# Sample attention with the cached values as the stationary operand

## The chip, the cores and the metric

The kernel runs on one core of a Trainium2 chip. The metric is the device time of one execution in microseconds (us), median of several. TensorE (PE in the rows) multiplies a *stationary* operand, which a weight load (PEld) puts into its array, by a *moving* operand, whose columns then stream through; its clock is granted at one of two levels, 1.2 and 2.4 GHz, which the rows show as 0.50 and 1.00. VectorE is DVE, ScalarE is ACT, and SyncE (SP) issues the DMAs spoken of here.

## The reference, cut to what matters

The program is one step of a decoder layer: projections and attention of 1024 prompt tokens, attention of 8 sample sequences over their caches, a convolution, branches, and a large expert stage that takes more than half of the time. Only the attention of the samples is touched. For each of the 8 sequences, with 8 new tokens and 8 head slots in each of 3 groups:

```python
k_all = jnp.concatenate([buf[:, :, 0], k[:, :, gi]], axis=1)
v_all = jnp.concatenate([buf[:, :, 1], v[:, :, gi]], axis=1)
...
scores = jnp.where(valid[None, :, None, :], scores, NEG_INF)
mx = jnp.max(scores, axis=-1, keepdims=True)
p = jnp.exp(scores - mx)
den = jnp.sum(p, axis=-1, keepdims=True)
out = jnp.einsum('nthj,ntjhc->nthc', p / den, vg)
```

A mask takes the place of the gather, and the three groups lie behind one another in one row of 1176 scores, so that one softmax over the row also combines the groups. All of it is in 32-bit floats.

## The kernel before, in words

`sample_attn` works through 8 blocks `b`, one for each sample sequence, with two buffers `x = b % 2`. A head slot and a token make a row, 64 rows in all; two head slots make a pair `s`, so there are 4 pairs with 16 rows each. Keys and values lie in 9 chunks of 128 cached positions and a last chunk of 24 new ones. The order of the work is written out by hand for each engine:

- TensorE (`block.tensor`): `scores(b)` (L728) is 24 instructions, 4 with 128 moving columns, 12 with 8 and 8 with 512, on 64 stationary columns. `turn_probs(b-1)` (L738 to L741) turns the divided probabilities, `turn(b+1)` (L718) the next queries and keys. `weigh_values(b-1)` (L755, L756) multiplies: for each pair the turned probabilities of its 16 rows (16 stationary columns) by the values (128 moving columns), 9 chunks and the new one, into 16 rows of bank 2. `turn_out(b-2)` (L764) turns that result, copied to `O`, back into columns: 128 stationary columns, 16 moving ones.
- A 32-bit matmul shows as two passes in the trace, each with a weight load of its own: 40 instructions of `weigh_values` are 80 passes.
- VectorE (`block.vector`): `copy_out(b-2)` (L681) moves the 16 rows to `O`; `mask_scores(b)` (L664, L666) adds the mask and takes the maximum; `copy_probs(b-1)` (L676, L677) copies half of the turned probabilities for `weigh_values`; `keep(b-2)` (L688) puts the turned result into `att`; `divide(b)` follows. ScalarE makes the exponential and the other half of the copies.
- SyncE (`block.sync`): the loads are in one queue. `load_keys(0)`, the mask, `load_keys(1)`, `load_values(0)` and `load_values(1)` are issued one behind the other; later ones wait until a buffer is free.

The stage lies between two block ends at which all engines meet: nothing of another stage runs beside it, but for what is still in flight.

Of the kernel before, what the change touches and what calls it, by code (L numbers as in the profile page):

```python
# [16 lines left out]
P = 128  # L17
# [3 lines left out]
DB, DS = 8, 8  # L21
# [5 lines left out]
AW = SLOTS * HD  # L27
# [522 lines left out]
def sample_attn(nc, io, k):  # L550
# [5 lines left out]
    CT = 9  # L556
# [4 lines left out]
    with ExitStack() as c:  # L561
# [11 lines left out]
        mask = sb("smask", [R, W])  # L573
        PTs = sb("PTss", [P, CT + 1, R])
        mx, nm, den, rden = sb("mx", [R, 1]), sb("snm", [R, 1]), sb("sden", [R, 1]), sb("srden", [R, 1])
        O = sb("O", [2 * DS, 2, AW])
        att = sb("att_new", [P, SP, NS])
        ps = c.enter_context(nc.psum_tensor("b_ps", [P, 8, 512], F32))
        S0 = 3 * 512 + 512 - P - NEW
# [4 lines left out]
        st_ready, st_done = sem("st_ready"), sem("st_done")  # L584
        s_ready, sm_ready, p_exp, p_ready = sem("ss_ready"), sem("ssm_ready"), sem("sp_exp"), sem("sp_ready")
        pt_ready, pt_act, pt_dve = sem("spt_ready"), sem("spt_act"), sem("spt_dve")
        pv_done, o_copied, o_turned, o_done = sem("pv_done"), sem("so_copied"), sem("so_turned"), sem("so_done")
        out_sem, consts, q_zero = sem("b_out"), sem("b_consts"), sem("b_q_zero")
        block = c.enter_context(nc.Block())

        @block.sync
        def _(sp):
            def load_keys(b):
                x = b % 2
                if b >= 2:
                    sp.wait_ge(s_ready, b - 1)
                for w in range(2):
                    sp.dma_start(new[:, x, w], io["s_qkv"][w, :, b]).then_inc(keys_in[x], 16)
                sp.dma_start(KT[:, x, :, :P], io["cache_kT"][b][:, :, :P]).then_inc(keys_in[x], 16)
                sp.dma_start(KT[:, x, :, P + NEW:], io["cache_kT"][b][:, :, P:]).then_inc(keys_in[x], 16)  # L600

            def load_values(b):
                x = b % 2
                if b >= 2:
                    sp.wait_ge(pv_done, b - 1)
                sp.dma_start(new[:, x, 2], io["s_qkv"][2, :, b]).then_inc(values_in[x], 16)
                sp.dma_start(V[:, x], io["cache_vS"][b]).then_inc(values_in[x], 16)

            load_keys(0)
            sp.dma_start(mask[:], io["c_mask_sample"]).then_inc(consts, 16)  # L610
            load_keys(1)
            load_values(0)
            load_values(1)
            load_keys(2)
            for b in range(3, DB):
                load_keys(b)
                load_values(b - 1)
            load_values(DB - 1)
            sp.wait_ge(o_done, DB)
            sp.dma_start(io["s_att"].rearrange("s p n -> p s n")[:, :, SEQ:], att[:]).then_inc(out_sem, 16)  # L620
            sp.wait_ge(out_sem, 16)
# [38 lines left out]
        @block.vector  # L660
        def _(dve):
            def mask_scores(b):
                dve.wait_ge(s_ready, b + 1)
                dve.tensor_tensor_reduce(S[:, b % 2], flat[:R, S0:S0 + W], mask[:], SCALE, LOW, ALU.add, ALU.max, mx[:])  # L664
                dve.drain()
                dve.tensor_scalar(nm[:], mx[:], -1.0, None, ALU.mult).then_inc(sm_ready, 1)  # L666

            def divide(b):
                dve.wait_ge(p_exp, b + 1)
                dve.reciprocal(rden[:], den[:])  # L670
                dve.drain()
                dve.tensor_scalar(S[:, b % 2], S[:, b % 2], rden[:], None, ALU.mult).then_inc(p_ready, 1)

            def copy_probs(b):
                dve.wait_ge(pt_ready, b + 1)
                dve.tensor_copy(PTs[:, 5:CT], ps[:, 7, :4 * R].rearrange("p (j r) -> p j r", j=4))  # L676
                dve.tensor_copy(PTs[:NEW, CT], ps[:NEW, 7, 4 * R:5 * R]).then_inc(pt_dve, 1)  # L677

            def copy_out(b):
                dve.wait_ge(pv_done, b + 1)  # L680
                dve.tensor_copy(O[:, b % 2], ps[:2 * DS, 2]).then_inc(o_copied, 1)  # L681

            def keep(b):
                dve.wait_ge(o_turned, b + 1)
                for h in range(2):
                    rng = slice(h * HD, (h + 1) * HD)
                    o = ps[rng, 1, 256:].rearrange("p (s n) -> p s n", n=2 * DS)[:, :SP, h * DS:(h + 1) * DS]
                    m = dve.tensor_copy(att[rng, :, b * DS:(b + 1) * DS], o)  # L688
                m.then_inc(o_done, 1)

            dve.wait_ge(consts, 16)
            mask_scores(0)
            divide(0)
            for b in range(1, DB):
                if b >= 2:
                    copy_out(b - 2)
                mask_scores(b)
                copy_probs(b - 1)
                if b >= 2:
                    keep(b - 2)  # L700
                divide(b)
            copy_out(DB - 2)
            copy_probs(DB - 1)
            keep(DB - 2)
            copy_out(DB - 1)
            keep(DB - 1)

        @block.tensor
        def _(pe):
            ident = k["ident"]  # L710

            def turn(b):
                x = b % 2
                pe.wait_ge(keys_in[x], 64 * (b // 2 + 1))
                for w in range(2):
                    for s in range(SP):
                        at = ((2 * x + w) * SP + s) * NEW
                        m = pe.transpose(ps[:, 0, at:at + NEW], new[:, x, w, s * P:(s + 1) * P], ident[:NEW, :NEW])  # L718
                m.then_inc(st_ready, 1)

            def scores(b):
                pe.wait_ge(st_done, b + 1)
                if b >= 1:
                    pe.wait_ge(sm_ready, b)
                pieces = [(0, 0, P)] + [(g, P + g * DS, DS) for g in range(NG)] + [(1, COL[1], 512), (2, COL[5], 512)]
                for g, at, w in pieces:
                    for s in range(SP):
                        m = pe.matmul(flat[:R, S0 + at:S0 + at + w], QB[:, g, s * 64:(s + 1) * 64],  # L728
                                      KT[:, b % 2, s, at:at + w], start=(s == 0), stop=(s == SP - 1))
                m.then_inc(s_ready, 1)  # L730

            def turn_probs(b):
                x = b % 2
                pe.wait_ge(p_ready, b + 1)
                if b >= 1:
                    pe.wait_ge(pt_act, b)
                    pe.wait_ge(pt_dve, b)
                pe.matmul(ps[:, 6, :R], S[:, x, :P], ident[:R, :R], start=True, stop=True)  # L738
                for j in range(1, CT):
                    pe.transpose(ps[:, 6 + j // 5, (j % 5) * R:(j % 5 + 1) * R], S[:, x, COL[j]:COL[j] + P], ident[:R, :R])  # L740
                pe.transpose(ps[:NEW, 7, 4 * R:5 * R], S[:, x, P:P + NEW], ident[:R, :R]).then_inc(pt_ready, 1)  # L741

            def weigh_values(b):
                x = b % 2
                pe.wait_ge(pt_act, b + 1)
                pe.wait_ge(pt_dve, b + 1)
                pe.wait_ge(values_in[x], 32 * (b // 2 + 1))
                if b >= 1:
                    pe.wait_ge(o_copied, b)
                for s in range(SP):  # L750
                    out = ps[:2 * DS, 2, s * P:(s + 1) * P]
                    rows = slice(s * 2 * DS, (s + 1) * 2 * DS)
                    cols = slice(s * P, (s + 1) * P)
                    for j in range(CT):
                        pe.matmul(out, PTs[:, j, rows], V[:, x, j, cols], start=(j == 0), stop=False)  # L755
                    m = pe.matmul(out, PTs[:NEW, CT, rows], new[:, x, 2, cols], start=False, stop=True)  # L756
                m.then_inc(pv_done, 1)

            def turn_out(b):
                pe.wait_ge(o_copied, b + 1)  # L760
                if b >= 1:
                    pe.wait_ge(o_done, b)
                for s in range(SP):
                    m = pe.matmul(ps[:, 1, 256 + s * 2 * DS:256 + (s + 1) * 2 * DS], O[:, b % 2, s * P:(s + 1) * P],  # L764
                                  ident[:2 * DS, :2 * DS], start=True, stop=True)
                m.then_inc(o_turned, 1)

            turn(0)
            scores(0)
            turn(1)  # L770
            for b in range(1, DB):
                scores(b)
                if b >= 2:
                    turn_out(b - 2)
                turn_probs(b - 1)
                if b + 1 < DB:
                    turn(b + 1)
                weigh_values(b - 1)
            turn_out(DB - 2)
            turn_probs(DB - 1)  # L780
            weigh_values(DB - 1)
            turn_out(DB - 1)

# [1473 lines left out]
```

## Time and profile before

| | us |
|---|---|
| three timed runs | 4798.47 median (4792.62, 4798.47, 4831.89) |
| the profiled execution's own time | 4800.55 |
| its span, first to last instruction | 4799.0 |
| sample attention in it, first DMA issue to last `att` copy | 933.2 to 1143.1 |

A row of a timeline gives start, length, engine, line, operation, output<-inputs, for a matmul rows\*columns of the stationary operand and partitions x columns of the moving one, then how many were merged, and in brackets the idle time before and what ended it. A row of the table by stretch gives the stretch and its length, the busy time of each engine with its instructions, the granted clock of TensorE, the mean busy share of the DMA engines, and GB/s.

### The profile page before, as it was taken

The numbers are of one execution on the slowest core, as the hardware profiler recorded it, in microseconds if no ns is written. First come the engines' busy times: TensorE is split into PE (matmuls) and PEld (weight loads), VectorE is DVE, ScalarE is ACT, GpSimd is POOL, SyncE is SP. The second block draws the span as 40 slices with busy tenths as digits, with TensorE's granted clock in tenths as the row PEclk, the third lists the DMA queues.
The fourth block names the chain that finished last, engine by engine and source line by source line (L and its number), as shares of the span: only waits on it lengthen the run. The fifth ranks groups of instructions, "written<-read, shape, count | busy, mean of one in ns | idle before, by whom it ended". The sixth has DMA issues, their size and how long they took to land. (4 is left out here: it accounts for less than half of the span.)

```text
span 4799.0 us, 64513 instructions
## 1 busy us (share of the span) xinstructions
PE 3962.5 (83%) x24889; PEld 3686.0 (77%) x24889; DVE 3043.2 (63%) x5862; ACT 1179.5 (25%) x2121; POOL 1759.1 (37%) x1228
## 2 busy tenths in 40 slices
PE   7897979798999897798066489888888888888882
PEld 7796969657999896687055488888888888888882
DVE  3332323212222234399888699989998999999984
ACT  1212121311111101143289122222222222222221
POOL 0000000000000002377500566666766666666644
PEclk8787879899999999888589699999999999999996
DMA  5433332252111244110024899999999999999973
GB/s 154 152 99 122 108 113 65 78 218 73 59 60 60 85 130 141 56 31 10 0 124 193 333 359 357 355 350 362 360 355 358 348 359 359 356 356 354 358 271 112
DMA packets 470701, 982.63 MB, mean 205 GB/s; under 512 B 49022, under 2 KB 267518, under 8 KB 467427
## 3 DMA queue, kind: packets, MB, share of 16 engines
q0 software_dynamic: 156704, 619.52, 34.6%
q1 hardware_dynamic: 312578, 355.11, 21.8%
q8 instruction: 166, 2.72, 0.2%
q10 hardware_dynamic: 1152, 4.46, 0.2%
q14 instruction: 101, 0.82, 0.1%
HBM read 901.43 MB, written 131.28 MB: 215 GB/s over the span
## 5 line engine op out<-in xcount | busy, mean ns | idle before, releaser
L1879 POOL DMA_INDIRECT u_row<-in_peer_u_dram,eid x512 | 785.1, 1533 | 703.1 <-DVE dots L1938 417.7
L59 PE MATMUL e_ps<-coef_h,v_h 128*128 128x288 f32 x2048 | 661.3, 323 | 243.6 <-DVE v_l L1907 199.4
L59 PE MATMUL e_ps<-hBh,u_h 128*128 128x288 f32 x2048 | 607.4, 297 | 62.8 <-DVE u_l L1900 62.8
L1954 DVE SCALAR_TENSOR_TENSOR f_row<-v_row,g_coef,f_row 128x1024 f32<-128x1024 f32 x508 | 650.9, 1281 | 6.1 <-DMA v_row<-in_peer_v_dram,eid 5.6
L1885 POOL DMA_INDIRECT v_row<-in_peer_v_dram,eid x512 | 573.1, 1119 | 197.4 <-issue 154.2
L59 PEld LDWEIGHTS e_ps<-coef_h,v_h 128*128 128x128 f32 x2048 | 414.8, 203 | 298.1 <-DVE v_l L1907 244.9
L60 PE MATMUL e_ps<-coef_l,v_h 128*128 128x288 f32 x2048 | 634.4, 310 | 0.0
L61 PE MATMUL e_ps<-coef_h,v_l 128*128 128x288 f32 x2048 | 632.1, 309 | 0.0
L1938 DVE CUSTOM_DVE_ANT_0 u_row<-u_row,h_row 128x1024 f32<-128x1024 f32 x512 | 620.9, 1214 | 10.1 <-DMA u_row<-in_peer_u_dram,eid 10.0
L61 PE MATMUL e_ps<-hBh,u_l 128*128 128x288 f32 x2048 | 607.0, 296 | 0.0
L60 PE MATMUL e_ps<-hBl,u_h 128*128 128x288 f32 x2048 | 606.9, 296 | 0.0
L59 PEld LDWEIGHTS e_ps<-hBh,u_h 128*128 128x128 f32 x2048 | 388.0, 189 | 63.7 <-DVE u_l L1900 63.7
L60 PEld LDWEIGHTS e_ps<-coef_l,v_h 128*128 128x128 f32 x2048 | 415.6, 203 | 0.0
L61 PEld LDWEIGHTS e_ps<-coef_h,v_l 128*128 128x128 f32 x2048 | 414.0, 202 | 0.0
L60 PEld LDWEIGHTS e_ps<-hBl,u_h 128*128 128x128 f32 x2048 | 388.0, 189 | 0.0
L61 PEld LDWEIGHTS e_ps<-hBh,u_l 128*128 128x128 f32 x2048 | 387.8, 189 | 0.0
L59 PE MATMUL c_ps<-xTh,c_wh 128*128 128x384 f32 (+1 forms) x960 | 317.1, 330 | 18.1 <-DVE c_wl L884 18.1
L61 PE MATMUL c_ps<-xTh,c_wl 128*128 128x384 f32 (+1 forms) x960 | 316.3, 329 | 0.0
L60 PE MATMUL c_ps<-xTl,c_wh 128*128 128x384 f32 (+1 forms) x960 | 316.2, 329 | 0.0
L1839 ACT ACTIVATE v_h<-v_raw 128x512 fp32r<-128x512 f32 x256 | 160.3, 626 | 624.1 <-PE e_ps L61 624.1
L281 POOL DMA_DIRECT2D s_att<-attS x4 | 2.3, 571 | 763.3 <-ACT attS L327 763.3
L840 POOL DMA_DIRECT2D s_gate<-gate x16 | 8.5, 531 | 709.6 <-ACT gate L871 709.6
(282 smaller groups left out, 8469.9 us busy)
## 6 DMA issues: line engine op xcount, KB each, us to landing
u_raw<-in_peer_uT_dram SPq DMA_DIRECT2D x128, 512.0 KB, 9.0
v_raw<-in_peer_vQ_dram SPq DMA_DIRECT2D x256, 256.0 KB, 8.5
s_g<-gate_block SPq DMA_DIRECT2D x9, 4096.0 KB, 11.2
x_gate<-s_g SPq DMA_DIRECT2D x64, 576.0 KB
out_o_kv_sample_dram<-in_cache_kv_w_dram POOLq DMA_DIRECT2D x2, 16256.0 KB, 94.6
c_raw<-in_w_in_dram SPq DMA_DIRECT2D x40, 512.0 KB, 3.8
w_raw<-in_w_in_dram SPq DMA_DIRECT2D x96, 192.0 KB, 3.7
cache_v<-in_cache_vS_dram SPq DMA_DIRECT2D x8, 2304.0 KB
```

The costliest lines, as they stand in the source:

```text
L59: pe.matmul(out, lh, rh, start=first, stop=False)
L60: pe.matmul(out, lh, rl, start=False, stop=False)
L61: return pe.matmul(out, ll, rh, start=False, stop=last)
L281: pool.dma_start(io["s_att"][s][:, :SEQ], attS[:]).then_inc(att_out, 16)
L840: pool.dma_start(io["s_gate"][x][j], gate[:, x]).then_inc(gate_out[x], 16)
L1839: act.activation(vh[:, n % 2], vraw[:, n % VR], ACT.Copy).then_inc(v_hi, 1)
L1879: pool.indirect_dma_start(urow[:, r % RING], None, io["peer_u"][0], bass.IndirectOffsetOnAxis(ap=eid[:, r:r + 1], axis=0)).then_inc(urow_i ...
L1885: pool.indirect_dma_start(vrow[:, r % RING], None, io["peer_v"][0], bass.IndirectOffsetOnAxis(ap=eid[:, r:r + 1], axis=0)).then_inc(vrow_i ...
L1938: dve.tensor_tensor_reduce(urow[:, r % RING], urow[:, r % RING], hrow[:, t % 2], 1.0, 0.0, ALU.mult, ALU.add, dots[:, s % 2, x:x + 1]).the ...
L1954: dve.scalar_tensor_tensor(out=f, in0=vrow[:, r % RING], scalar=coef[:, s % 2, x:x + 1], in1=f, op0=ALU.mult, op1=ALU.add).then_inc(weighe ...
```

## The change

`weigh_values` exchanges its operands: the values are stationary (128 columns of a pair) and the turned probabilities are moving (16 columns). The result then already has the shape that `turn_out` made, so `turn_out`, `copy_out`, `O` and their semaphores go; `keep` reads `weigh_values`' result itself, which is put into banks 1 and 2 by turns, and moves ahead of `mask_scores` on VectorE. SyncE waits for the first key block before it issues the second, and for the second before it issues values.

```diff
             load_keys(0)
             sp.dma_start(mask[:], io["c_mask_sample"]).then_inc(consts, 16)
+            sp.wait_ge(keys_in[0], 64)
             load_keys(1)
+            sp.wait_ge(keys_in[1], 64)
             load_values(0)
...
-            def copy_out(b):
-                dve.wait_ge(pv_done, b + 1)
-                dve.tensor_copy(O[:, b % 2], ps[:2 * DS, 2]).then_inc(o_copied, 1)
-
             def keep(b):
-                dve.wait_ge(o_turned, b + 1)
+                dve.wait_ge(pv_done, b + 1)
...
-                    o = ps[rng, 1, 256:].rearrange("p (s n) -> p s n", n=2 * DS)[:, :SP, h * DS:(h + 1) * DS]
+                    o = ps[rng, 1 + b % 2].rearrange("p (s n) -> p s n", n=2 * DS)[:, :SP, h * DS:(h + 1) * DS]
...
-                if b >= 1:
-                    pe.wait_ge(o_copied, b)
+                if b >= 2:
+                    pe.wait_ge(o_done, b - 1)
                 for s in range(SP):
-                    out = ps[:2 * DS, 2, s * P:(s + 1) * P]
+                    out = ps[:, 1 + x, s * 2 * DS:(s + 1) * 2 * DS]
...
-                        pe.matmul(out, PTs[:, j, rows], V[:, x, j, cols], start=(j == 0), stop=False)
-                    m = pe.matmul(out, PTs[:NEW, CT, rows], new[:, x, 2, cols], start=False, stop=True)
+                        pe.matmul(out, V[:, x, j, cols], PTs[:, j, rows], start=(j == 0), stop=False)
+                    m = pe.matmul(out, new[:, x, 2, cols], PTs[:NEW, CT, rows], start=False, stop=True)
```

TensorE before, from the end of one block's scores on (here a size is that of the output):

```order
L728 MATMUL b_ps<-KT,QB 64x512 x8
L764 MATMUL b_ps<-ident,O 128x16 x4
L738 MATMUL b_ps<-ident,Ss 128x64
L740 MATMUL b_ps<-ident,Ss 128x64 x8
L741 MATMUL b_ps<-ident,Ss 24x64
L718 MATMUL b_ps<-ident,new 128x24 x8
L755 MATMUL b_ps<-cache_v,PTss 16x128 x9
L756 MATMUL b_ps<-new,PTss 16x128
```

The same place now:

```order
L721 MATMUL b_ps<-KT,QB 64x512 x8
L731 MATMUL b_ps<-ident,Ss 128x64
L733 MATMUL b_ps<-ident,Ss 128x64 x8
L734 MATMUL b_ps<-ident,Ss 24x64
L711 MATMUL b_ps<-ident,new 128x24 x8
L748 MATMUL b_ps<-PTss,cache_v 128x16 x9
L749 MATMUL b_ps<-PTss,new 128x16
```

`turn_out` is gone between scores and the turning of probabilities, and the weighing has 128 output rows and 16 columns where it had 16 and 128.

VectorE in one turn of the loop before:

```order
L681 COPY O<-b_ps 16x512
L664 ISA Ss,mx<-b_ps,smask 64x1176
L664 ISA mx 64x1
L666 TENSOR_SCALAR snm<-mx 64x1
L676 COPY PTss<-b_ps 128x256
L677 COPY PTss<-b_ps 24x64
L688 COPY att_new<-b_ps 64x4x8 x2
L670 RECIPROCAL srden<-sden 64x1
```

and now:

```order
L685 COPY att_new<-b_ps 64x4x8 x2
L665 ISA Ss,mx<-b_ps,smask 64x1176
L665 ISA mx 64x1
L667 TENSOR_SCALAR snm<-mx 64x1
L677 COPY PTss<-b_ps 128x256
L678 COPY PTss<-b_ps 24x64
L671 RECIPROCAL srden<-sden 64x1
```

The copies to `att` stand ahead of the masking, where the copy to `O` stood; the masking still stands ahead of the copies that the weighing waits for.

## Rows read from the trace of the kernel before

**Rows 1.** The page's head.

```profile
span 4799.0 us, 64513 instructions
```

**Rows 2.** Waits from 930 to 1146 us: who<-for whom: total us, times, longest.

```profile
DVE Ss L664 <- PE b_ps L728: 100.6, 8, 42.0
...
PE b_ps L718 <- DMA KT<-in_cache_kT_dram: 23.6, 2, 20.7
```

**Rows 3.** Table by stretch: two of the eight stretches of `weigh_values`, and the eight's sum.

```profile
1070.90:1080.43 9.53, 9.53 (x80) 7.06 (x80) 1.18 (x4) 1.95 (x5) 0.00 (x0) 1.00 0.69 255
1092.38:1103.48 11.10, 11.10 (x80) 7.67 (x80) 1.17 (x3) 1.95 (x5) 0.00 (x0) 0.85 0.01 1
...
sum 85.25, PE 85.23 PEld 60.17 DVE 8.22 ACT 12.78 POOL 0.00; mean PE 10.65 PEld 7.52 DVE 1.03 ACT 1.60 POOL 0.00
```

**Rows 4.** Table by stretch: `scores` of the first block and of the seventh.

```profile
950.62:964.47 13.85, 13.85 (x49) 7.01 (x50) 0.00 (x0) 0.00 (x0) 0.00 (x0) 0.66 0.92 370
...
1080.43:1089.78 9.35, 9.35 (x50) 4.44 (x49) 0.68 (x1) 0.00 (x0) 0.00 (x0) 1.00 0.67 258
```

**Rows 5.** Timeline between one block's scores and its weighing.

```profile
1000.68 0.96 PEld L764 LDWEIGHTS b_ps<-ident,O 16*128 16x128 f32 x8 [0.81 <-issue]
...
1002.69 0.42 DVE L676 COPY PTss<-b_ps 128x256 f32<-128x256 f32 x1 [0.30 <-PE b_ps L741]
...
1003.34 3.08 PE L755 MATMUL b_ps<-cache_v,PTss 128*16 128x128 f32 x18
```

**Rows 6.** Table by stretch, one us each: about the same place.

```profile
1000.00:1001.00 1.00, 1.00 (x5) 0.32 (x3) 0.21 (x1) 0.00 (x0) 0.00 (x0) 1.00 0.04 18
...
1002.00:1003.00 1.00, 1.00 (x17) 0.89 (x16) 0.63 (x4) 0.31 (x1) 0.00 (x0) 1.00 0.10 25
...
1004.00:1005.00 1.00, 1.00 (x9) 0.78 (x7) 0.00 (x0) 1.00 (x2) 0.00 (x0) 0.67 0.98 264
...
1007.00:1008.00 1.00, 1.00 (x7) 0.72 (x7) 0.00 (x0) 0.00 (x0) 0.00 (x0) 0.63 0.97 377
```

**Rows 7.** Timeline of prompt attention: 128 stationary columns, 64 moving.

```profile
501.22 1.81 PE L506 MATMUL a_ps<-vP,PTs 128*128 128x64 f32 x8
...
503.67 3.51 PE L506 MATMUL a_ps<-vP,PTs 128*128 128x64 f32 x16
```

**Rows 8.** Table by stretch: the same place.

```profile
501.00:507.00 6.00, 6.00 (x32) 6.00 (x30) 0.45 (x2) 1.20 (x2) 0.00 (x0) 0.50 0.28 38
```

**Rows 9.** Timeline about the last two blocks' weighing.

```profile
1125.06 0.68 DVE L681 COPY O<-b_ps 16x512 f32<-16x512 f32 x1 [7.50 <-PE b_ps L756]
...
1126.79 0.43 PE L738 MATMUL b_ps<-ident,Ss 64*128 64x64 f32 x2
...
1128.79 4.00 PE L755 MATMUL b_ps<-cache_v,PTss 128*16 128x128 f32 x18 [0.68 <-ACT PTss L646]
...
1133.26 2.50 PE L755 MATMUL b_ps<-cache_v,PTss 128*16 128x128 f32 x18
```

**Rows 10.** Timeline of the stage's start: first load, and TensorE's first three turnings.

```profile
933.24 1.63 SPq L598 DMA_DIRECT2D new<-s_qkv  x2
...
948.67 1.04 PE L718 MATMUL b_ps<-ident,new 24*128 24x24 f32 x8 [20.66 <-DMA KT<-in_cache_kT_dram]
...
964.40 0.67 PE L718 MATMUL b_ps<-ident,new 24*128 24x24 f32 x8
...
979.58 0.67 PE L718 MATMUL b_ps<-ident,new 24*128 24x24 f32 x8 [2.96 <-DMA KT<-in_cache_kT_dram]
```

**Rows 11.** Table by stretch, one us each: the DMA engines during the first loads.

```profile
940.00:941.00 1.00, 0.00 (x0) 0.00 (x0) 0.00 (x0) 0.00 (x0) 0.00 (x0) 0.50 1.05 410
...
944.00:945.00 1.00, 0.00 (x0) 0.00 (x0) 0.00 (x0) 0.00 (x0) 0.00 (x0) 0.50 1.09 159
```

**Rows 12.** DMA issues from 930 to 1160 us: output<-input, engine, how many, KB each.

```profile
cache_v<-in_cache_vS_dram SPq DMA_DIRECT2D x8, 2304.0 KB
KT<-in_cache_kT_dram SPq DMA_DIRECT2D x8, 2048.0 KB
KT<-in_cache_kT_dram SPq DMA_DIRECT2D x8, 256.0 KB
```

More of the change, by code:

```diff
@@ L575, in sample_attn @@
         mx, nm, den, rden = sb("mx", [R, 1]), sb("snm", [R, 1]), sb("sden", [R, 1]), sb("srden", [R, 1])
-        O = sb("O", [2 * DS, 2, AW])
         att = sb("att_new", [P, SP, NS])
@@ L586, in sample_attn @@
         pt_ready, pt_act, pt_dve = sem("spt_ready"), sem("spt_act"), sem("spt_dve")
-        pv_done, o_copied, o_turned, o_done = sem("pv_done"), sem("so_copied"), sem("so_turned"), sem("so_done")
+        pv_done, o_done = sem("pv_done"), sem("so_done")
         out_sem, consts, q_zero = sem("b_out"), sem("b_consts"), sem("b_q_zero")
@@ L677, in copy_probs, with keep @@
                 dve.tensor_copy(PTs[:NEW, CT], ps[:NEW, 7, 4 * R:5 * R]).then_inc(pt_dve, 1)
-            def copy_out(b):
+            def keep(b):
                 dve.wait_ge(pv_done, b + 1)
-                dve.tensor_copy(O[:, b % 2], ps[:2 * DS, 2]).then_inc(o_copied, 1)
-            def keep(b):
-                dve.wait_ge(o_turned, b + 1)
                 for h in range(2):
                     rng = slice(h * HD, (h + 1) * HD)
-                    o = ps[rng, 1, 256:].rearrange("p (s n) -> p s n", n=2 * DS)[:, :SP, h * DS:(h + 1) * DS]
+                    o = ps[rng, 1 + b % 2].rearrange("p (s n) -> p s n", n=2 * DS)[:, :SP, h * DS:(h + 1) * DS]
                     m = dve.tensor_copy(att[rng, :, b * DS:(b + 1) * DS], o)
@@ L695, in _ @@
                 if b >= 2:
-                    copy_out(b - 2)
+                    keep(b - 2)
                 mask_scores(b)
                 copy_probs(b - 1)
-                if b >= 2:
-                    keep(b - 2)
                 divide(b)
-            copy_out(DB - 2)
             copy_probs(DB - 1)
             keep(DB - 2)
-            copy_out(DB - 1)
             keep(DB - 1)
@@ L754, in weigh_values @@
                     for j in range(CT):
-                        pe.matmul(out, PTs[:, j, rows], V[:, x, j, cols], start=(j == 0), stop=False)
-                    m = pe.matmul(out, PTs[:NEW, CT, rows], new[:, x, 2, cols], start=False, stop=True)
+                        pe.matmul(out, V[:, x, j, cols], PTs[:, j, rows], start=(j == 0), stop=False)
+                    m = pe.matmul(out, new[:, x, 2, cols], PTs[:NEW, CT, rows], start=False, stop=True)
                 m.then_inc(pv_done, 1)
[L759 to L766, printed above, removed]
             turn(0)
@@ L772, in _ @@
                 scores(b)
-                if b >= 2:
-                    turn_out(b - 2)
                 turn_probs(b - 1)
@@ L778, in _ @@
                 weigh_values(b - 1)
-            turn_out(DB - 2)
             turn_probs(DB - 1)
             weigh_values(DB - 1)
-            turn_out(DB - 1)
 def conv_gates(nc, io, k):
```

## The prediction

> **What bounds it now.** I read the page first, for the span [rows 1], then the waits between 930 and 1146 us, where the changed stage lies. There VectorE waits for the scores of TensorE for 100.6 us in all, and TensorE for a key block for 23.6 us, in two waits [rows 2]. TensorE waits for little else, so the stage is a chain on TensorE behind a start that the loads set. The table by stretch then gives TensorE's pieces. Eight stretches of weighing take 85.25 us together: 9.53 us where the clock stays high, 11.10 us where it is low for a part (0.85) [rows 3]. A block's scores take 9.35 us at the high clock; the first, which begins at the low one (mean 0.66), takes 13.85 us [rows 4].
>
> The stretches of one us show when the clock falls. Scores end at 1000.68, where the small turnings begin [rows 5]. TensorE is then busy all the time (1.00 at 1002), its weight loads too (0.89), and still the clock goes to 0.5 in the us from 1004: by its mean of 0.67 at about 1004.34, 3.66 us after the last matmul with 512 moving columns [rows 6]. It comes back at about 1007.74 (mean 0.63) [rows 6], under passes with 128 moving columns. So here it fell while the weight loads were busy nearly all the time, and rose again under the weighing as it is now.
>
> **The weighing, exchanged.** The number of passes stays 80 per block. Each now loads 128 columns and streams 16, where it loaded 16 and streamed 128. The nearest row at the high clock is the removed turning of the output, of the same form but for 16 stationary rows: 8 passes in 0.96 us, 0.12 each [rows 5], so 80 take 9.6 us against 9.53 us now [rows 3]. By itself, the exchange gains nothing. At the low clock the nearest row has 128 loaded columns and 64 moving: (3.51 - 1.81) / 8 = 0.2125 us per pass [rows 7], at a granted clock of 0.50 with weight loads busy in all 6.00 us [rows 8], so 17.0 us. Twenty passes of today's weighing at the low clock, with the change to the chunk of 24 rows in them, take 1133.26 - 1128.79 = 4.47 us [rows 9], or 17.9 us per block. I take 17.9, since that change stays, and keep 17.0 as the lower end.
>
> **Which clock.** After the change nothing between the scores of one block and those of the next has more than 64 moving columns, and the weighing has 16. The clock should thus fall in every block, as it did at 1004.34, and not return before the next scores. From the end of scores to the weighing it is 1003.34 - 1000.68 = 2.66 us now [rows 5]; I take off 0.30 (below), leaving 2.36. Falling 3.66 us after the scores, the clock lets 3.66 - 2.36 = 1.3 us of the weighing run at the high level, 1.3 / 9.5 = 14% of it; the other 86% takes 0.86 x 17.9 = 15.4 us. That makes 16.7 us for each of the first seven blocks. The eighth weighing has no scores ahead of it and is low throughout, 17.9. Sum: 7 x 16.7 + 17.9 = 134.8, against 85.25 [rows 3]: **+49.5 us**. Ends: falling 2 us later and at 17.0 us, 3.3 + 0.65 x 17.0 = 14.4, so 7 x 14.4 + 17.0 - 85.25 = +32.5; low everywhere, 8 x 17.9 - 85.25 = +58.
>
> The Trainium skill, "TensorE: Matmul & The Clock Gate", section "Loop structure matters more than you think", says that the loop nest decides whether matmuls stay warm, and that matmuls which follow immediately keep them so. By that rule the changed weighing, which has no idle time, would stay at the high clock, and the sum would be the first rival's. The busy row at 1002 before the fall [rows 6] speaks against it here.
>
> **The scores behind it.** Scores of the third to eighth block, six, now begin at the low clock, as the first block's did: 13.85 - 9.35 = +4.5 us [rows 4]. There the clock came back only under the 512-column passes. A return 1.6 us sooner would save 0.8 us, so 3.7 is the other end; I take 4.1, and 6 x 4.1 = **+24.6 us** (22.2 to 27). The second block's scores follow the first's as now.
>
> **What goes.** `turn_out` takes 1.0 us between scores and turning, but only 0.30 of it is on the path: VectorE's copy of probabilities, which the weighing waits for, was idle 0.30 us for TensorE [rows 5], and with TensorE earlier it stands behind the masking. `keep`, now ahead of the masking, runs while scores run, in VectorE's wait of 100.6 us [rows 2]; without that cover its two short copies would cost less than the 0.68 us copy that they replace. Six loops give -1.8 us. Behind the last two weighings nothing covers it: the copy to `O` starts at 1125.06 and the next turning at 1126.79 [rows 9], 1.73 us; the last block has the same chain, so 2 x 1.73 = -3.5 us. Together **-5.3 us**. That `weigh_values` now waits for `keep` two blocks before costs nothing, as that copy ends a whole scores stretch earlier. ScalarE's part is unchanged.
>
> **The loads.** The first key block, issued from 933.24, is used at 948.67 [rows 10]. It, the mask and its small parts are some 2.7 MB; at the 410 GB/s of the us at 940 [rows 11] that is 6.6 us, so it could be there at about 944. The rate falls to 159 at 944 [rows 11], when small pieces of the second block and the mask flow. I take 946, a gain of 2.7 (0 to 4.7). Behind SyncE's new wait stand the second keys, both values, and the third keys. The second keys, alone, take between 9 us (bytes at that rate, and issue) and the first's 15.4 us: I take 12, so 958, in time for their use at 946 + 964.40 - 948.67 = 961.7 [rows 10]. Then values, values and keys follow, 3 x 2304 KB [rows 12]: 7.1 MB, 17 us at 410 GB/s, 2 us until they flow, up to 5 us of tail, so 977 to 982. TensorE would turn the third block at 946 + 979.58 - 2.96 - 948.67 = 974.0 [rows 10], hence waits until then; now it does so at 979.58. I take **0** (-5.5 to +5): the earlier start is given back at the third block.
>
> **Sum.** 49.5 + 24.6 - 5.3 + 0 = +68.8 us on the profiled execution's 4800.55 (its span of 4799.0 [rows 1] and 1.55 around it), so 4869.4. That execution is 2.1 above the median of the runs shown, so I forecast **4867 us**, 1.4% slower.
>
> **The rivals.**
> - *Not slower: the clock holds* (0.08). Loading 128 columns at each pass counts as work enough, and the high clock stays as long as TensorE doesn't idle. Weighing is 8 x 9.6 = 76.8 (-8.5), with -5.3: -13.8, or 4784.7 on the median. The rule of the Trainium skill named above would have it so. It decides at the first weighing: either the clock is high at its end or not. For it: at 1070.90 the clock stayed high through such a change of work [rows 3]. Against it: the fall at 1004 with the loads at 0.78 to 0.89 busy [rows 6].
> - *Half* (0.06). The fall comes in some blocks only, as now, where one weighing keeps 1.00 and another has 0.85 [rows 3]. With four of eight blocks, half of 74.1, less 5.3, is +31.8: 4830.
> - *The loads come too late* (0.03). With the clock held, a third key block later than now by 10 us brings 4795. The tail of a load is the only thing for it.
> - That the change is not what it says I leave out: the order of instructions shows the exchanged operands in all blocks.
>
> **Numbers.** My case has 0.83. Its low ends together give 32.5 + 22.2 - 5.3 - 5.5 = +44, 4842; its high ends 58 + 27 - 3.5 + 5 = +86.5, 4885; one of three runs shown stood 33 us above the median, so I let the range reach 4895. The rivals lie outside. 1% is 48 us, about what a measurement of this kernel can tell from no change. Slower by over 1% means above 4846, nearly all of my case: 0.80. Within 1%: 0.18, the rivals and the low end. Faster by over 1%: 0.02.
>
> **What would show it.** Weighing stretches of 16 to 18 us at a mean clock near 0.55; scores of 13 to 14 us from the third block on; gaps between scores and weighing of 2.3 us; the third turning near 979; the stage ending near 1212 instead of 1143. A weighing of 9.6 us at clock 1.00 would refute the main step; passes at the low clock much off 0.22 us would mis-size it.

## The result and the profile after

The changed kernel took 4880.8 us (median of 6 runs, 4856.86 to 4919.7), the kernel before 4798.69 us beside it (6 runs, 4786.25 to 4831.89). The ratio is 1.0159, with a 95% interval from 1.0099 to 1.0219: slower, as forecast (4867, range 4842 to 4895; one of the six runs, 4919.7, lies above that range).

The profiled execution of the changed kernel has a span of 4892.7 us, 93.7 more than before [rows 1]. Not all of that is the change. The table by stretch (columns as in front) gives the last loop of prompt attention, which lies ahead of the changed stage, in the kernel before and then in the changed one:

```profile
863.10:915.00 51.90, 51.42 (x330) 40.51 (x330) 22.91 (x96) 31.19 (x96) 0.00 (x0) 1.00 0.06 8
```

```profile
857.60:949.60 92.00, 91.51 (x330) 71.27 (x330) 22.88 (x96) 30.98 (x96) 0.00 (x0) 0.52 0.04 5
```

The same 330 passes take 51.90 us at the high clock and 92.00 at the low one. That code is the same in both kernels, so the stage of interest starts 33.0 us later (first load at 966.20 instead of 933.24 [rows 10]) through a loop that the change doesn't touch. From the first load to the last copy the stage takes 274.1 us (966.20 to 1240.28) where it took 209.9, so **+64.2 us**; what follows it is 3.5 us shorter. 33.0 + 64.2 - 3.5 = 93.7.

The times of the two kernels show the same two levels: before, 4786 to 4799 and 4831 to 4832; after, 4857 to 4867, 4894 to 4896, and one of 4920. Between the lower groups lie some 68 us (medians 4863 and 4795.5). That these levels are prompt attention's loop is seen where one kernel was profiled at both: the one with 512 moving columns (below) took 4770.63 us with this loop at the high clock and 4801.67 us with it at the low one.

The eight weighings after, by stretch, with their sum (before: 85.25 us [rows 3]):

```profile
1015.96:1033.90 17.94, 17.94 (x81) 17.64 (x80) 0.98 (x2) 1.99 (x5) 0.00 (x0) 0.50 0.20 72
1049.42:1064.78 15.36, 15.36 (x81) 15.08 (x81) 0.98 (x2) 1.36 (x3) 0.00 (x0) 0.60 0.43 160
...
1203.66:1219.53 15.87, 15.87 (x81) 15.58 (x81) 0.98 (x2) 0.84 (x2) 0.00 (x0) 0.57 0.00 1
1221.86:1239.75 17.89, 17.89 (x80) 17.61 (x80) 0.20 (x1) 0.00 (x0) 0.00 (x0) 0.50 0.00 0
sum 130.05, PE 130.04 PEld 127.78 DVE 7.05 ACT 9.30 POOL 0.00; mean PE 16.26 PEld 15.97 DVE 0.88 ACT 1.16 POOL 0.00
```

Weight loads are busy in 127.78 of 130.05 us, and the mean clock is 0.50 to 0.60: +44.8 us. The scores of the first, second, third and last block, and the sum of all (before 79.26 us by the same stretches; 13.85 for the first block, 9.35 for a later one [rows 4]):

```profile
982.15:995.76 13.61, 13.61 (x50) 7.03 (x50) 0.00 (x0) 0.00 (x0) 0.00 (x0) 0.68 0.65 227
997.64:1006.98 9.34, 9.34 (x49) 4.44 (x49) 0.98 (x2) 1.26 (x2) 0.00 (x0) 1.00 0.98 398
1033.90:1047.22 13.32, 13.32 (x50) 6.92 (x49) 0.38 (x2) 0.00 (x0) 0.00 (x0) 0.69 0.47 181
...
1188.78:1201.47 12.69, 12.69 (x50) 6.79 (x49) 0.38 (x2) 0.00 (x0) 0.00 (x0) 0.73 0.51 190
sum 100.84, PE 100.83 PEld 52.67 DVE 3.24 ACT 1.26 POOL 0.00; mean PE 12.60 PEld 6.58 DVE 0.41 ACT 0.16 POOL 0.00
```

That is +21.6 us, all of it in the blocks behind a weighing at the low clock. One us each, about the second weighing and the scores behind it:

```profile
1050.00:1051.00 1.00, 1.00 (x12) 1.00 (x11) 0.15 (x1) 0.78 (x2) 0.00 (x0) 1.00 0.44 138
1052.00:1053.00 1.00, 1.00 (x8) 1.00 (x9) 0.00 (x0) 0.00 (x0) 0.00 (x0) 0.70 0.88 319
1053.00:1054.00 1.00, 1.00 (x6) 1.00 (x6) 0.00 (x0) 0.00 (x0) 0.00 (x0) 0.50 1.00 385
...
1072.00:1073.00 1.00, 1.00 (x2) 0.23 (x1) 0.00 (x0) 0.00 (x0) 0.00 (x0) 0.56 0.78 332
1073.00:1074.00 1.00, 1.00 (x4) 0.29 (x3) 0.00 (x0) 0.00 (x0) 0.00 (x0) 1.00 0.09 37
```

TensorE and its loads are busy for the whole us at 1050, 1052 and 1053, and in the middle of it, by the mean of 0.70 at about 1052.4, the clock falls, as in [rows 6]; passes per us go from 12 to 6. It returns at about 1072.9, under the 512-column pieces of the scores. Of the rest of the stage, the start is 1.4 us shorter, the gap between the second scores and the first weighing 4.5 us longer (8.98 instead of 4.48), and the six later gaps between scores and weighing together 2.0 us shorter; between the last two weighings 1.4 us are gone and behind the last 1.7. Unrounded, these five come to -2.2 us. Sum: 44.8 + 21.6 - 2.2 = 64.2.

### The profile page after: what moved, and what is told of

Its sections match the earlier page's. It is cut to its first block and busy times, and to the rows that moved or that the text cites. A ratio compares the mean times of both kernels' runs of the same rounds, so it can differ in the third digit from the quotient of the medians.

```text
span 4892.7 us, 64369 instructions
## 1 busy us (share of the span) xinstructions
PE 4057.7 (83%) x24825; PEld 3782.6 (77%) x24825; DVE 3037.4 (62%) x5854; ACT 1179.0 (24%) x2121; POOL 1761.5 (36%) x1228
```

## The experiments

Two theories stood at the start. The **clock theory**: the exchanged weighing streams 16 columns behind loads of 128, the clock falls in it and returns only in the next scores. Its rivals: that loading 128 columns in each pass is what costs, whatever streams, and that SyncE's new waits make the stage longer. All lengths of a stage below go from the first load's issue to the last copy.

**Operands alone.** The changed kernel without the two waits:

```diff
             load_keys(0)
             sp.dma_start(mask[:], io["c_mask_sample"]).then_inc(consts, 16)
-            sp.wait_ge(keys_in[0], 64)
             load_keys(1)
-            sp.wait_ge(keys_in[1], 64)
```

> The changed kernel without SyncE's two new waits: operands exchanged, loads in the old order. The clock theory (in the exchanged weighing TensorE streams so few columns that the clock falls, and it comes back only in the next scores): the eight weighings still take 127 to 135 us together (130.05 in the changed kernel, 85.25 before), the scores from the third block on 12.5 to 13.9 us, and the stage, from the first load's issue to the last copy, 266 to 274 us against 274.1; the 3 us that the loads cost in the changed kernel come back. The rival that the waits in SyncE's queue make the stage longer: it falls to 210 to 230 us.

Measured: the weighings take 128.76 us together, the scores from the third block on 12.9 to 13.6, the stage 269.0 us. The exchange alone thus brings 59 of the 64 us, and the two waits are not what costs most. Its eight weighings together:

```profile
sum 128.76, PE 128.75 PEld 126.39 DVE 7.04 ACT 9.31 POOL 0.00; mean PE 16.09 PEld 15.80 DVE 0.88 ACT 1.16 POOL 0.00
```

**Loads alone.** The kernel before with the two waits:

> The kernel before with SyncE's two new waits alone. The clock theory: weighings 82 to 90 us together, the stage 209.9 + 3 = 213 us (210 to 217), the third turning of queries later by some 2 to 3 us after the first issue than the 46.3 us of before. The rival that the loads' order is what costs: the stage is 250 us or more. My own forecast for the loads was 0 (-5.5 to +5).

Measured: the stage takes 210.9 us, 1.0 more than before; but its last weighing happened to run at the high clock (9.6 us instead of 12.06), and without that luck it would be about 3.5. The third turning of queries waited 8.96 us and began 49.83 us after the first issue, instead of 46.34:

```profile
1012.55 1.05 PE L720 MATMUL b_ps<-ident,new 24*128 24x24 f32 x8 [8.96 <-DMA KT<-in_cache_kT_dram]
```

**Same loads, 128 moving columns.** The weighing of the changed kernel, in the old order of loads, with a moving operand that starts at the same column and runs over 128, into a whole bank:

```diff
-                    out = ps[:, 1 + x, s * 2 * DS:(s + 1) * 2 * DS]
+                    out = ps[:, 1 + x, s * N:(s + 1) * N]
...
-                        pe.matmul(out, V[:, x, j, cols], PTs[:, j, rows], start=(j == 0), stop=False)
+                        pe.matmul(out, V[:, x, j, cols], turned[:, j * R + s * 2 * DS:j * R + s * 2 * DS + N],
+                                  start=(j == 0), stop=False)
```

(`turned` is `PTs` with its chunks in one row, made longer by two chunks of zeros; N is 128. The short chunk of new positions, 8 of the 80 passes, still streams 16.)

> Operands exchanged, loads in the old order, and each pass of the weighing streams 128 columns of turned probabilities where 16 are wanted; the other 112 products are never read. Same weight loads, eight times the moving columns. The clock theory: the clock holds as before the change, the eight weighings take 75 to 88 us at mean clocks of 0.8 to 1.0, scores 9.3 to 9.4 us, and the stage is 196 to 206 us, less than the 209.9 of before, since the turning of the output stays gone. The rival that loading 128 stationary columns in each pass is what costs: weighings at 130 us or more, the stage at 270 us or more.

```profile
1017.00:1027.07 10.07, 10.07 (x81) 9.47 (x81) 0.98 (x2) 1.36 (x3) 0.00 (x0) 1.00 0.66 244
1038.97:1050.67 11.70, 11.70 (x80) 11.04 (x80) 0.98 (x2) 1.02 (x2) 0.00 (x0) 0.85 0.56 207
...
sum 88.57, PE 88.56 PEld 83.25 DVE 7.05 ACT 9.32 POOL 0.00; mean PE 11.07 PEld 10.41 DVE 0.88 ACT 1.16 POOL 0.00
```

These are two of its weighings and the sum of all eight. With as many loads and eight times the columns, the weighing falls from 130.05 us (128.76 in the same order of loads) to 88.57 us, at clocks of 0.85 to 1.00. The rival of the loads is out. What the columns changed is the return: in five of the eight the clock still fell, but it came back within the weighing (in the second one shown it was low from 1039.3 to 1042.7), and all scores from the second block on took 9.33 to 9.36 us. Its own forecasts were missed by little: 88.57 where 75 to 88 stood, 207.3 us for the stage where 196 to 206 stood, since a weighing at the high clock took 10.07 us and not 9.6. The stage is 2.6 us shorter than before: that is what the exchange was worth with a clock that fell in five weighings, as it did before the change (means of 0.78 to 0.85 in five of eight).

**64 moving columns.** As above with N = 64.

> As the kernel with 128 moving columns, but with 64, half as many as are loaded. The clock theory: the first us of a weighing lie behind the small turnings, so the clock still falls, and 64 columns do not bring it back within the weighing: weighings 115 to 132 us, scores from the third on 11.5 to 13.9, the stage 262 to 275 us, hardly better than with 16. If the clock held with 64, weighings would be 72 to 85 us and the stage below 210. The rival that the loads of stationary columns cost: 130 us, and the same with 128.

```profile
1058.26:1074.73 16.47, 16.47 (x80) 15.85 (x80) 0.98 (x2) 1.02 (x2) 0.00 (x0) 0.56 0.41 147
1090.80:1100.65 9.85, 9.85 (x80) 9.47 (x80) 0.98 (x2) 1.37 (x3) 0.00 (x0) 1.00 0.68 250
...
sum 124.49, PE 124.48 PEld 120.00 DVE 7.05 ACT 9.15 POOL 0.00; mean PE 15.56 PEld 15.00 DVE 0.88 ACT 1.14 POOL 0.00
```

In six weighings the clock fell 1.9 to 3.0 us after their start and did not return; the last began at the low clock and kept it. One kept the high clock to its end, 9.85 us, and the scores behind it took 9.36. The stage was 259.4 us, a little under the expected 262. All seven that begin behind scores were entered at clock 1.00, so neither the instructions nor the level at entry tells the one that held from the six that fell. What does is not shown.

**The wide pieces of the scores first.** In the changed kernel:

```diff
-                pieces = [(0, 0, P)] + [(g, P + g * DS, DS) for g in range(NG)] + [(1, COL[1], 512), (2, COL[5], 512)]
+                pieces = [(1, COL[1], 512), (2, COL[5], 512), (0, 0, P)] + [(g, P + g * DS, DS) for g in range(NG)]
```

> The changed kernel with the pieces of each block's scores in another order: the 512-column ones first, then those with 128 and 8. Same work. The clock theory: entered at the low clock, the clock comes back under the 512-column pieces at the start, and the small ones run at the high clock: scores from the third block on 10.7 to 11.9 us instead of 12.7 to 13.3, so the stage is 6 to 13 us shorter than the changed kernel's 274.1; a fall may also come sooner in the weighing, since it lies nearer behind the small pieces, which gives 1 to 2 us per block back. A rival, that the scores are longer in the changed kernel for the loads that run beside them: no change, 12.7 to 13.3 us.

```profile
988.46:999.15 10.69, 10.69 (x50) 4.98 (x49) 0.38 (x2) 0.00 (x0) 0.00 (x0) 0.87 0.56 225
...
1001.36:1019.12 17.76, 17.76 (x81) 17.46 (x81) 0.98 (x2) 1.36 (x3) 0.00 (x0) 0.50 0.38 138
```

Third scores, and the weighing behind them. Scores became shorter as expected in three blocks (10.7 us) and by less in three (12.2); all eight took 90.93 us, 9.9 less. The rival that loads beside them made them long is out: the work was the same and so were the loads, and with 128 moving columns the scores took 9.35 us beside them. But the forecast for the stage was missed: 273.9 us against 274.1. The small pieces now lie ahead of the turnings, and the clock fell sooner: within 0.2 us of the weighing's start in three blocks and 1.6 to 1.7 us into it in three, where in the changed kernel it was 2.3 to 3.0. The weighings took 138.5 us, 8.5 more. The low stretch was only moved.

**Which wait of SyncE's costs.** The kernel before with the second wait alone:

> The kernel before with only SyncE's second new wait (values behind the second key block), keys as before. In the kernel with both waits the third turning of queries came 49.83 us after the first issue, in the one before at 46.34. If it is the values' delay that makes the third key block late: 47 to 49 us, with the second turning near 31 us as before. If it is the first wait, which lets the queue run dry between the key blocks: 46 to 46.5 us.

Measured: third turning 46.05 us after the first issue, second at 29.11, stage 210.4 us. The second wait costs nothing that shows. With both waits the third turning came at 48.79 and 49.83, without the first at 43.61, 46.34 and 46.05. That leaves the first wait, behind which the second key block is issued only when the first has landed (at 980.17 in the changed kernel, 13.97 us after the first issue, instead of 3.98). No kernel had the first wait alone, so whether it needs the second beside it is open.

**512 moving columns.** The kernel before, with the probabilities of all 64 rows stationary and a whole chunk of values moving, and the output turned in single passes:

```diff
-                for s in range(SP):
...
-                    for j in range(CT):
-                        pe.matmul(out, PTs[:, j, rows], V[:, x, j, cols], start=(j == 0), stop=False)
-                    m = pe.matmul(out, PTs[:NEW, CT, rows], new[:, x, 2, cols], start=False, stop=True)
+                for j in range(CT):
+                    pe.matmul(ps[:R, 2], PTs[:, j], V[:, x, j], start=(j == 0), stop=False)
+                m = pe.matmul(ps[:R, 2], PTs[:NEW, CT], new[:, x, 2], start=False, stop=True)
...
+                    m = pe.transpose(ps[:, 1, s * R:(s + 1) * R], O[:, b % 2, s * P:(s + 1) * P], ident[:R, :R])
```

> The kernel before with another weighing: all 64 rows of turned probabilities stationary and all 512 columns of values moving, 20 passes per block instead of 80 (three quarters of the products are not read), and the output of 64 rows turned back by four single-pass turnings; loads as before. The clock theory: 20 passes of 0.427 us at the high clock, 8.6 us per block where it doesn't fall and 10.0 to 10.6 where it falls, 70 to 84 us for the eight together against 85.7, the stage 192 to 206 us against 209.9. If passes with redundant rows cost more than their columns: the weighing stays at 9.6 us and the stage at 207 to 211.

```profile
997.40:1006.24 8.84, 8.84 (x21) 2.54 (x21) 1.17 (x3) 1.61 (x4) 0.00 (x0) 1.00 0.75 274
...
sum 72.88, PE 72.87 PEld 20.82 DVE 8.21 ACT 10.86 POOL 0.00; mean PE 9.11 PEld 2.60 DVE 1.03 ACT 1.36 POOL 0.00
```

The second weighing and the sum. Four times the products in a quarter of the passes take 72.88 us where the kernel before took 85.25, and only the first of the eight ran below clock 1.00. The stage is 193.0 us, 16.9 less than before, 12.4 of them in the weighings; the shorter turning of the output is in this edit too.

> The kernel with 512 moving columns of values, timed beside the kernel before. Its stage took 193.0 us against 209.9, and single times of every kernel here stand on two levels some 35 to 40 us apart, by the clock of prompt attention's last loop (52 us at the high clock, 92 at the low). The clock theory: 15 to 30 us less than before, ratio 0.994 to 0.997, its interval perhaps across 1 for the two levels. If the gain is given back in a later stage: ratio 0.999 to 1.001.

Measured: 4805.27 us (12 runs, 4754.69 to 4814.66) against 4815.89 (23 runs, 4774.8 to 4829.88), ratio 0.9973 (0.9937 to 1.001). As expected, the interval reaches across 1: the two levels hide 14 us in a median. Sorted, both kernels have a lower group (4754.69 to 4772.7, and 4774.8 to 4794.9) and an upper one (4801.67 to 4814.66, and 4813.51 to 4829.88), and in each the medians differ by some 14 us. The whole time alone doesn't show the gain; the stage in its trace does (189.8 us in this profiled execution).

**The same means in prompt attention.** The kernel before with 128 moving columns in that stage's weighing:

```diff
-                    v = vR[:, j, h * HD:(h + 1) * HD] if g == 0 else vP[:, j, (g - 1) * P + h * HD:(g - 1) * P + (h + 1) * HD]
-                    m = pe.matmul(ps[:, OBANK[u % 3], :HD], PTs[:, u % 2, x * P:(x + 1) * P], v,
+                    v = vR[:, j, :P] if g == 0 else vP[:, j, (g - 1) * P:g * P]
+                    m = pe.matmul(ps[:, OBANK[u % 3], :P], PTs[:, u % 2, x * P:(x + 1) * P], v,
```

> The kernel before, sample attention untouched; in prompt attention the weighing of the values streams the 128 columns of both heads of a slot pair instead of the 64 of one (half is not read). There the same loop runs at the low clock in three of its four turns, 88 to 96 us, and at the high one in 54 us. The clock theory: 128 moving columns are free behind the 128 loaded ones, and the clock comes back in the second half of the loop at the latest: the three low turns shorten to 55 to 80 us each, the whole time falls by 30 to 110 us to 4690 to 4770. The rival that what decides is the idle time in front of the loop and not its columns: no change, 4786 to 4832, or some us more for the added columns.

(The copy of the result takes the columns of its own head.) Its first and last loop, and for comparison the first of the kernel before:

```profile
165.90:261.10 95.20, 83.69 (x331) 62.40 (x332) 26.16 (x98) 33.88 (x98) 0.00 (x0) 0.59 0.23 79
...
824.30:910.40 86.10, 85.57 (x330) 63.72 (x330) 23.00 (x97) 31.02 (x96) 0.00 (x0) 0.58 0.03 5
```

```profile
165.80:271.70 105.90, 92.87 (x331) 72.35 (x332) 26.14 (x98) 33.82 (x98) 0.00 (x0) 0.51 0.22 76
```

The first three loops take 95.2, 99.9 and 95.2 us instead of 105.9, 111.6 and 108.0: some 12 us less each, but not the 55 to 80 us that were expected. The mean clock over a loop (0.57 to 0.59 now, 0.51 and twice 0.58 before) hides where it was high. Each loop has a wait for loads in it. Behind that wait TensorE took 69.4 to 69.6 us before, at 0.50 to the end; now it takes 59.6 to 62.0 us, the last 11 to 14 of them at 1.00. This gives 7 to 10 us of each gain; the rest is that the wait ends 0.9 to 4.3 us sooner after the loop's start. Ahead of the wait the second and third loop ran at 1.00 before and now fall to 0.50 within some 4 us; the wait takes that up, as it is 13.8 and 11.0 us now and was 27.9 and 24.2. One time of 4793.19 us stood against 4821.17 for the kernel before on that chip.

**Both together.**

> 512 moving columns of values in sample attention and 128 in prompt attention's weighing, timed beside the kernel before. The single ones gave 17 us in their stage, and some 10 us in each of the first three loops of prompt attention. The clock theory: the gains add, 45 to 65 us less than before at the same level of the last loop, ratio 0.985 to 0.992. If they don't add, for a common cause in the clock: ratio 0.993 to 0.997.

Measured: 4772.66 us (12 runs, 4735.6 to 4784.7) against 4815.89, ratio 0.9911 (0.9876 to 0.9946). The interval lies below 1, so this version beats both kernels; the gains add, to a little less than expected: 43 us by the medians, where 45 to 65 at the same level were named, and 42 and 48 us between the medians of the lower and of the upper groups.

## Why the prediction was right

- *The weighing at the high clock is a tie*: right, as far as it ran there. The first 20 passes of the second weighing at the high clock begin at 1049.42 and the next at 1051.82, 0.12 us per pass, as taken from the removed turning. At the low clock 20 passes took 4.48 us (1015.96 to 1020.44), 17.94 us for a whole weighing, where 17.9 stood.
- *The clock falls in every weighing and returns only in the next scores*: right for the second to the seventh; the first and the last were low from their start. That the 16 columns are the cause is shown by the kernel with 128: it differs from the one with the operands alone in the columns and in where the results lie, its weight loads are the same, and in it the clock comes back within the weighing. The rule of the Trainium skill, "TensorE: Matmul & The Clock Gate", section "Loop structure matters more than you think", on matmuls that follow immediately, didn't decide here: in the us at 1053 TensorE and its loads were busy for 1.00 and the clock was at 0.50.
- *When it falls*: mis-sized. 3.66 us behind the scores were taken from one fall; measured were 4.5 to 5.2 us (1047.22 to 1052.4 in the second weighing), so 2.3 to 3.0 us of six weighings ran at the high clock and not 1.3, and they took 15.4 to 15.9 us, less than the 16 to 18 named as the sign. The first, behind the 7.1 us wait for keys, took 17.94 and not 16.7. The weighings cost +44.8 us instead of +49.5.
- *The scores behind it*: +21.6 us instead of +24.6, just under the low end of 22.2: the six took 12.7 to 13.3 us, on average 3.6 us more than before, where 4.1 (3.7 to 4.5) stood.
- *What goes*: right for the gaps, 2.20 us in most blocks where 2.36 stood. All in all -5.2 us against -5.3. Six loops gave 2.0 us and not the 6 of `turn_out`'s length, as forecast: TensorE's turned probabilities were there at 1048.17, when ScalarE's copy began, but VectorE's began at 1048.78, right behind the masking.
- *The loads*: mis-sized. 0 was taken, +3.1 was measured: the start gained 1.4 us and not 2.7, and the gap ahead of the first weighing grew by 4.5. The second wait alone costs nothing that shows, so the values' delay by itself is not the reason; that leaves the first wait.
- *The sum*: +64.2 us in the stage against +68.8. That it came so near is in part luck: the weighings (-4.7) and the scores (-3.0) were put too high and the loads (+3.1) too low. The median of 4880.8 lies 14 above the forecast all the same: three of the six runs stood on or above the upper level of prompt attention's loop, so the median falls between the two groups, while the forecast was set from a median on the lower level.
- *The rivals*: the clock did not hold, and did not fall in some blocks only. What the change would have brought with the clock held was put at -13.8 us; the kernel with 128 columns, whose clock still fell in five weighings, gained 2.6 us in its stage. That its one time of 4788.92 is near the rival's 4784.7 shows little, as prompt attention's last loop ran at the high clock in it.

## What to carry to other kernels

When operands are exchanged, count for each form both what is loaded and what streams: a stretch that loads 128 columns and streams 16 is as long as its mirror image at the high clock, but here it lost that clock, and the work behind it began at the low one too. Redundant moving columns can be worth their products: 512 of them in a quarter of the passes were faster than 128 or 16. Where a neighbouring stage has two levels, read a change of a few us from the stage in the trace, not from the whole time.

## What the runs showed that was not expected

- The last loop of prompt attention runs in 52 us or in 92 us with the same 330 passes, from one execution to another, for both kernels; between the groups of times lie 31 to 39 us. In every trace in which this loop is unchanged TensorE comes to it at the high clock; where it falls, it falls soon after the loop's start (at 861.3 in the changed kernel, whose loop starts at 857.6). What decides there was not tried.
- With 64 moving columns the same instructions kept the high clock in one weighing (9.85 us) and lost it 1.9 to 3.0 us after their start in six (15.7 to 16.5 us), all entered at the high clock.
- Moving the wide pieces of the scores ahead took 9.9 us out of the scores and put 8.5 us into the weighings.
